# One trunk layer with a top-4-of-32 MoE: expert blocks of 128 and 64 slots in native fp32 in place of 128-slot blocks in split fp32r

## The edit

The experts are ranked by their number of tokens (experts 0 and 1 are held at the front). The first 16 get a block of 128 slots each, the last 16 a block of 64; blocks come in quads of 128, 128, 64 and 64. Tokens beyond an expert's capacity go to overflow blocks, and the number of quads is rounded up, so that any overflow adds a whole quad. The rounding and the subtraction of the weights, of the rows and of the hidden rows are gone: TensorE reads the raw chunks with fp32 operands, one matmul where there were three. A block of 64 slots puts the even 512 columns of the output on partitions 0 to 63 and the odd ones on 64 to 127, as two matmuls with 64 weight columns each, issued in turn. The ring has 16 raw chunks, four of which (the last) wait until the router is through; a chunk is loaded again when all four groups of matmuls have passed the one 16 before it. TensorE reads the table ahead of its first w1. The diff, cut to its core:

```diff
+QUAD = (P, P, DH, DH)
+NBIG = E * QUAD.count(P) // len(QUAD)
+SMALL = DH
+NPIN = 2
+ROWS = sum(QUAD)
+ROW_OF = [sum(QUAD[:j]) for j in range(len(QUAD))]
+MAXO = 18
+MAXQ = (E + 2 * MAXO) // len(QUAD)
+MAXB = MAXQ * len(QUAD)
...
+RING = 16
+QCH = 48
...
+        ring = [raw[:, i, :] for i in range(4)] + [ring_c[:, i, :] for i in range(2)]
+        ring += [ring_b[:, i, :] for i in (1, 4, 2, 5, 0, 3)] + [ring_d[:, i, :] for i in range(4)]
...
+            def load(u, n, src, k):
+
+                slot = ring_slot(n)
+                if isinstance(u, int) and u == 0 and n < RING:
+                    if n < NRAW:
+                        sp_.wait_ge(chunk_read, N_RAW1 - NRAW + n + 1)
+                    elif n == 4:
+                        sp_.wait_ge(mix_ok, 2)
+                    elif n == 6:
+                        sp_.wait_ge(chunk_used, N_SPL1 - 2)
+                    elif n == 8:
+                        sp_.wait_ge(chunk_used, N_SPL1)
+                    elif n == 12:
+                        sp_.wait_ge(arena_free, 1)
                 else:
-
-                    sp_.wait_ge(chunk_read, read_up_to(i, q - (NRAW if isinstance(i, int) and i == 0 and q < NRAW
-                                                               else ERAW)))
-                dst = raws[slot] if k == 1 else raws[slot].rearrange("p (k n) -> p k n", k=k)
-                sp_.dma_start(dst, src).then_inc(raw_full[slot], 16)
+                    for g in used:
+                        sp_.wait_ge(g, chunks_to(u, n - RING))
+                dst = ring[slot] if k == 1 else ring[slot].rearrange("p (k n) -> p k n", k=k)
+                sp_.dma_start(dst, src).then_inc(ring_full[slot], 16)
...
-            def split_expert(i, q):
-
-                act.wait_ge(raw_full[raw_slot(q)], raw_use(i, q))
...
-                act.copy(his[spl_slot(q)], raws[raw_slot(q)]).then_inc(hi_ready, 1)
...
+            def copy_x(b, kind):
                 act.wait_ge(x_turned, b + 1)
-                act.copy(xT_hi[:, :, :], ps[:, 6:8, :].rearrange("p b (k n) -> p (b k) n", n=P)).then_inc(xT_hi_ok, 1)
-
-            def hidden_hi(b):
+                src = ps[:, 6:8, :].rearrange("p b (k n) -> p (b k) n", n=P)[:, :, 0:kind]
+                act.copy(xT_e[:, 0:KT * kind].rearrange("p (k n) -> p k n", n=kind), src).then_inc(xTe_ok, 1)
+
+            def copy_hidden(b, kind):
                 act.wait_ge(hid_turned, b + 1)
-                act.copy(hidT_hi[:, :, :], ps[:, 6:8, :].rearrange("p b (k n) -> p (b k) n", n=P)).then_inc(hidT_hi_ok, 1)
...
-            def lo_expert(i, q):
...
-                dve.tensor_tensor(los[spl_slot(q)], raws[raw_slot(q)], his[spl_slot(q)].bitcast(F32),
-                                  ALU.subtract).then_inc(chunk_read, 1)
...
+            dve.scalar_tensor_tensor(out=key_col[0:E, :], in0=ps[0:E, 3, 0:1], scalar=float(E),
+                                     in1=kb_col[0:E, :], op0=ALU.mult, op1=ALU.add)
+            step(dve.scalar_tensor_tensor(out=key_row[:, :], in0=cnt, scalar=float(E), in1=kb_row[:, :],
+                                          op0=ALU.mult, op1=ALU.add))
+            dve.tensor_scalar(key_lt[0:E, :], key_row[0:E, :], key_col[0:E, 0:1], None, ALU.is_lt).then_inc(order_in, 1)
+
+            dve.wait_ge(order_ok, 1)
+            place = ps[:, 2, 0:E]
+            step(dve.tensor_scalar(is_small[:, :], place, float(NBIG), None, ALU.is_ge))
+            dve.tensor_scalar(cap_row[:, :], is_small[:, :], float(SMALL - SLOTS), float(SLOTS), ALU.mult, ALU.add)
...
+            dve.tensor_scalar(over[:, 0, :], over[:, 3, :], 0.0, None, ALU.is_gt)
...
+            dve.tensor_scalar(nq_i[:, :], over[0:1, 1, E - 1:E], float(2 * (E // 4 - 1) + 1), None, ALU.add)
...
+            dve.tensor_scalar(expert_of[0:1, MAXB + 1:MAXB + 2], nq_i[:, :], 1, None, ALU.logical_shift_right)
...
+            def swiglu(u, j):
+                b, kind = 4 * u + j, QUAD[j]
+                w = D * kind // P
+                for g in used:
+                    dve.wait_ge(g, chunks_to(u, (w1_at(j) if j > 0 or isinstance(u, int) else -W2C) + W1C - 1))
+                dve.tensor_scalar(gate_c[:, 0:w], psf[:, 0:w], LIMIT, None, ALU.min).then_inc(gate_ok, 1)
+                dve.tensor_scalar(up_c[:, 0:w], psf[:, w:2 * w], LIMIT, -LIMIT, ALU.min, ALU.max).then_inc(up_ok, 1)
...
-            def w_chunk(i, q, bank0, banks, a_hi, a_lo, ktiles, width, last_):
-
-                pe.wait_ge(hi_ready, used_up_to(i, q))
-                pe.wait_ge(chunk_read, read_up_to(i, q))
-                hi, lo = his[spl_slot(q)], los[spl_slot(q)]
-                for n, k in enumerate(ktiles):
-                    for a, w in ((a_hi, hi), (a_hi, lo), (a_lo, hi)):
-                        for b in range(banks):
-                            o = n * width + b * 512
-                            ins = mm(ps[:, bank0 + b, :], a[:, k, :], w[:, o:o + 512], start=False,
-                                     stop=last_ and k == ktiles[-1] and a is a_lo, skip_group_check=True)
-                ins.then_inc(chunk_used, 1)
-
...
+            def w1_run(u, j):
...
+                x_k = xT_e[:, 0:KT * kind].rearrange("p (k n) -> p k n", n=kind)
+                for c_ in range(W1C):
+                    n = c_ + (w1_at(j) if j > 0 or isinstance(u, int) else -W2C)
+                    pe.wait_ge(ring_full[ring_slot(n)], ring_count(u, n))
+                    w = ring[ring_slot(n)]
+                    for q in range(4):
+                        if kind == P:
+                            out_, cols = ps[:, q, :], slice(q * 512, (q + 1) * 512)
+                        else:
+                            side, part = q % 2, q // 2
+                            out_ = ps[DH * side:DH * side + DH, part, :]
+                            cols = slice(part * D + side * 512, part * D + side * 512 + 512)
+                        mm(out_, x_k[:, c_, :], w[:, cols], start=False, stop=c_ == W1C - 1,
+                           skip_group_check=True).then_inc(used[q], 1)
+
+            def w2_run(b, kind, u, n0):
...
+                h_k = hidT[:, 0:KT * kind].rearrange("p (k n) -> p k n", n=P)
                 for c_ in range(W2C):
+                    n = n0 + c_
+                    pe.wait_ge(ring_full[ring_slot(n)], ring_count(u, n))
+                    w = ring[ring_slot(n)]
+                    for half in range(2):
+                        k = 2 * c_ + half
+                        for q in range(2):
+                            cols = slice(half * D + q * 512, half * D + q * 512 + 512)
+                            if kind == P:
+                                out_, lhs = ps[:, 4 + q, :], h_k[:, k, :]
+                            else:
+                                out_ = ps[DH * q:DH * q + DH, 4, :]
+                                lhs = h_k[:, k % 4, DH * (k // 4):DH * (k // 4) + DH]
+                            mm(out_, lhs, w[:, cols], start=False, stop=k == KT - 1,
+                               skip_group_check=True).then_inc(used[2 * half + q], 1)
...
+            def step_of(u, j):
+                b = 4 * u + j
+                w1_run(u, j)
+                turn_x(b + 1)
+                if not isinstance(b, int) or b >= 1:
+                    w2_run(b - 1, QUAD[j - 1], u, w2_at(j - 1))
+                turn_hidden(b, QUAD[j])
...
+            nq = pe.value_load(expert_of[0:1, MAXB + 1:MAXB + 2], min_val=E // 4 - 1, max_val=MAXQ - 1) + 1
+            for j in range(len(QUAD)):
+                step_of(0, j)
+            with pe.Fori(1, nq) as u:
+                for j in range(len(QUAD)):
+                    step_of(u, j)
+            w2_run(4 * nq - 1, QUAD[3], nq, -W2C)
```

More of the change, by code:

```diff
@@ L89, with w1_at, w2_at, ring_slot @@
 N_ADA_END = max(n for n, s in enumerate(STREAM) if s[0] == "ada") + 1
[L90 to L119, removed]
+assert QCH == len(QUAD) * EC and QCH % RING == 0
+def w1_at(j):
+    return EC * j - W2C if j > 0 else 0
+def w2_at(j):
+    return EC * (j + 1) - W2C + W1C
+def ring_slot(n):
+    return n % RING
+def ring_count(u, n):
+    before = N_RAW1 // NRAW if ring_slot(n) < NRAW else 0
+    return 16 * (before + n // RING + 1) + u * (16 * QCH // RING)
+def chunks_to(u, n):
+    return u * QCH + (n + 1)
 def job_chunks(j):
@@ L263, in trunk_layer @@
         over = R("over", [P, 4, E])
+        key_row = R("key_row", [P, E])
+        key_col = R("key_col", [P, 1])
+        key_lt = R("key_lt", [P, E], BF16)
+        rank_i = R("rank_i", [P, E], I32)
+        even_i = R("even_i", [P, E], I32)
+        is_small = R("is_small", [P, E])
+        cap_row = R("cap_row", [P, E])
+        blk_row = R("blk_row", [P, E])
         slot4 = R("slot4", [P, TOPK, NT])
@@ L276, in trunk_layer @@
         r_val = R("r_val", [P, TOPK, NT * E])
-        assert R.pos <= c0
-        K = Region(F.pos + (ERAW - NRAW) * CW * 4 + 2 * D * 4)
+        assert R.pos <= c0 and 12 * 1024 + 4 * E * E <= 24 * 1024
+        top = limit - 2 * CW * 4
```

(223 more changed lines are left out.)

294 lines of the change are left out of this document (114 added, 180 removed).

## The computation

```python
D_MODEL, SEQ, N_EXPERTS, TOP_K, D_EXPERT = 1024, 512, 32, 4, 1024    # all float32
...
def clamped_swiglu(hh):
    gate, up = jnp.split(hh, 2, axis=-1)
    gate = jnp.minimum(gate, SWIGLU_LIMIT)
    up = jnp.clip(up, -SWIGLU_LIMIT, SWIGLU_LIMIT)
    return gate * jax.nn.sigmoid(SWIGLU_ALPHA * gate) * (up + 1.0)

def moe_ffn(h, w_router, b_router, w1, b1, w2, b2):
    logits = (h @ w_router + b_router).astype(jnp.float32)
    top_logit, top_e = lax.top_k(logits, TOP_K)
    top_w = jax.nn.softmax(top_logit, axis=-1)
    # each of the 512 * 4 (token, expert) pairs:
    #   y = clamped_swiglu(h[tok] @ w1[e] + b1[e]) @ w2[e] + b2[e], summed with top_w per token
...
x = x + gt_m * rms_norm((g_sb * y_sb + g_ca * y_ca) @ w_out, g_post_mix)   # attention part, unchanged
h2 = rms_norm(x, g_pre_ffn) * (1.0 + sc_f) + sh_f
x = x + gt_f * rms_norm(moe_ffn(h2, ...), g_post_ffn)
```

## Baseline

| what | before |
|---|---|
| median (lowest to highest) of 3 runs | 1819.36 us (1819.22 to 1822.24) |
| span of the profiled execution | 1817.5 us |
| TensorE busy, instructions | 1690.1 us (93%), 7471 |
| VectorE, ScalarE busy | 1372.4 us (76%), 1086.2 us (60%) |
| HBM read, written | 502.59 MB, 30.16 MB: 293 GB/s over the span |
| weight chunk loads of the experts | 256 + 128, 1024.0 KB each |
| block results stored | 32, 512.0 KB each |
| chain that ended last | PE 79% (the expert matmuls of L1718: 51%), DVE 8%, ACT 6%, DMA 2% |

### Profiler output for the unedited kernel

The page is one execution under the profiler, slowest core; times in us unless marked ns, Lnnn a source line. Parts: engine busy times, 40 slices in busy tenths (PEclk is TensorE's granted clock), DMA queues, the critical chain, the costliest instruction groups (busy, mean ns, idle before and its releaser), DMA issues.

```text
span 1817.5 us, 22430 instructions
## 1 busy us (share of the span) xinstructions
PE 1690.1 (93%) x7471; PEld 1318.3 (73%) x7471; DVE 1372.4 (76%) x970; ACT 1086.2 (60%) x805; POOL 138.0 (8%) x221
## 2 busy tenths in 40 slices
PE   3999999999948999999999999999999999999960
PEld 3888666688737777777777777777777777777750
DVE  6742234344677889898898988989889898889956
ACT  4322567632325666776667766676666766767732
POOL 2000000001210000000000000000000000000005
PEclk8999799999969999999999999999999999999985
DMA  9864411023536899999989999899998999989936
GB/s 355 327 230 139 168 64 59 6 94 140 221 140 244 331 368 353 352 360 380 375 338 359 368 374 368 339 364 363 368 378 339 363 364 370 369 346 364 365 119 227
DMA packets 112530, 524.84 MB, mean 289 GB/s; under 512 B 15103, under 2 KB 15151, under 8 KB 76463
## 3 DMA queue, kind: packets, MB, share of 16 engines
q1 hardware_dynamic: 94640, 459.32, 65.4%
q0 software_dynamic: 13200, 48.28, 7.3%
q10 hardware_dynamic: 4658, 16.80, 2.3%
HBM read 502.59 MB, written 30.16 MB: 293 GB/s over the span
## 4 chain that ended last, share of the span: by engine, by line
PE 79%; DVE 8%; ACT 6%; issue 3%; DMA 2%; ACTq 1%; POOL 0%; SPq 0%; DVEq 0%; POOLq 0%
PE ps L1718 51%; PE ps L1452 6%; PE ps L1454 6%; PE ps L1453 6%; DVE w_lo L1205 4%; PE ps L1705 3%; ACT w_hi L876 3%; ACT y_out L937 2%; PE ps L1592 1%; PE ps L1618 1%; PE ps L1607 1%; PE ps L1746 1%; PE ps L1546 1%; DMA raw<-in_w_ada 1%; PE ps L1557 1%
## 5 line engine op out<-in xcount | busy, mean ns | idle before, releaser
L1205 DVE TENSOR_TENSOR w_lo<-raw,w_hi 128x2048 fp32r<-128x2048 f32 x192 | 431.4, 2287 | 30.6 <-ACT w_hi L876 23.2
L876 ACT CAST w_hi<-raw 128x2048 fp32r<-128x2048 f32 x192 | 360.4, 1908 | 51.6 <-PE ps L1718 37.6
L1205 DVE TENSOR_TENSOR w_lo<-raw_more,w_hi 128x2048 fp32r<-128x2048 f32 x96 | 219.9, 2290 | 46.1 <-ACT w_hi L876 46.1
L876 ACT CAST w_hi<-raw_more 128x2048 fp32r<-128x2048 f32 x96 | 183.0, 1906 | 85.0 <-PE ps L1718 66.0
L1718 PE MATMUL ps<-w_hi,xT_hi 128*128 128x512 f32 x768 | 218.4, 406 | 1.9
L1718 PE MATMUL ps<-w_lo,xT_hi 128*128 128x512 f32 x768 | 211.7, 397 | 0.0
L1718 PE MATMUL ps<-w_hi,xT_lo 128*128 128x512 f32 x768 | 211.0, 396 | 0.0
L1205 DVE TENSOR_TENSOR lo_more<-raw,hi_more 128x2048 fp32r<-128x2048 f32 x64 | 146.5, 2290 | 56.4 <-ACT hi_more L876 56.3
L1718 PEld LDWEIGHTS ps<-w_hi,xT_hi 128*128 128x128 f32 x768 | 140.3, 189 | 56.2 <-DVE w_lo L1205 14.9
L1718 PEld LDWEIGHTS ps<-w_lo,xT_hi 128*128 128x128 f32 x768 | 145.1, 189 | 35.6
L1718 PEld LDWEIGHTS ps<-w_hi,xT_lo 128*128 128x128 f32 x768 | 144.6, 188 | 35.5
(11 more groups left out here) (293 smaller groups left out, 2756.8 us busy)
## 6 DMA issues: line engine op xcount, KB each, us to landing
raw<-in_w_e SPq DMA_DIRECT2D x256, 1024.0 KB, 7.8
raw_more<-in_w_e SPq DMA_DIRECT2D x128, 1024.0 KB, 7.8
raw<-in_w_ada SPq DMA_DIRECT2D x24, 1024.0 KB, 7.5
expert_rows<-y_out ACTq DMA_DIRECT2D x32, 512.0 KB, 7.8
raw<-in_w_in SPq DMA_DIRECT2D x12, 1024.0 KB, 6.2
raw<-in_w_gate SPq DMA_DIRECT2D x8, 1024.0 KB, 5.1
raw<-in_w_out SPq DMA_DIRECT2D x4, 1024.0 KB, 5.1
x_in<-in_x POOLq DMA_DIRECT2D x4, 512.0 KB, 9.4
```

The source lines that it names most:

```text
L876: act.copy(his[spl_slot(q)], raws[raw_slot(q)]).then_inc(hi_ready, 1)
L1205: dve.tensor_tensor(los[spl_slot(q)], raws[raw_slot(q)], his[spl_slot(q)].bitcast(F32), ALU.subtract).then_inc(chunk_read, 1)
```

## Measured

Slower: a run takes 2.5% more time than it did.

| | before | after |
|---|---|---|
| median (lowest to highest) of 4 runs | 1819.45 us (1819.22 to 1822.24) | 1863.86 us (1861.21 to 1866.95) |
| ratio, 95% interval | | 1.0246 (1.0229 to 1.0263), slower |
| span of the profiled execution | 1817.5 us | 1861.7 us |
| first bias matmul of the experts | 539.98 us | 556.15 us |
| end of the last w2 | 1764.7 us | 1810.3 us |

From the page of the changed kernel: the first lines of its parts 1 and 2, the issues of weight chunks (their counts add up to 432, where before there were 384), and then, from the fuller view of its DMA issues, the stores of the block results (out<-in, engine, count, size, median us to landing).

The account below looks back on a forecast made before the run. TensorE was taken to set the expert stage's pace, with DMA a near second. Cheaper blocks (74 us) and the start (2 us) gave 1819 - 74 - 2 = 1743 us; the forecast was 1742 us, range 1700 to 1850.

Parts of the forecast that it names:

- the number of blocks in the sum: Expert stage: 32 blocks, at a mean of 35.3 us against 37.6, making 74 us less.
- the strongest way to the other side: Expert stage: a lighter expert exceeds 64 tokens, adding 4 x 35.3 = 141 us, about 1880 us; slower overall had chance 0.24.
- The cost of a large block: Expert block of 128 slots: 48 fp32 matmuls of about 0.89 us, 42.7 + 3.9 = 46.6 us.
- The pairs of half width: Expert block of 64 slots: 24 matmul pairs run together, 21.4 us plus about 2.6 for the rest, 24 us.
- DMA: Expert stage: weights and rows need 378 GB/s, with a limit near 390, so it stays just behind TensorE.
- The start of the experts: Ahead of the expert blocks: early chunks save perhaps 8 us, ranking and the table wait give back about 6.
- The 8 us: Start of the expert stage: what chunks loaded ahead were to save, perhaps 8 us.
- The sum for 32 blocks: Whole kernel: 1819 - 74 - 2 = 1743 us, with a few us possible either way from waits or the last block.

## Afterwards

### Why the prediction was wrong: a ninth quad of blocks

**The main cause of the outcome is four more blocks (a quad of 128, 128, 64 and 64 slots), 137 us.** The kernel became slower, 1863.86 us for 1819.45 us, although each block became cheaper. It ran 36 blocks where 32 would do. With experts 1 and 2 held at the front of the ranking in place of 0 and 1, and nothing else changed, 32 blocks were run and the kernel took 1727.35 us, 5.1% below the kernel before. The pair of runs also shows who overflowed. With 1 and 2 held, the 16 large blocks take in every expert that has more than 64 tokens; with 0 and 1 held they do not. The two differ only in whether expert 0 or expert 2 is held, so expert 0 has at most 64 tokens, and held in a large block it pushed exactly one expert with more than 64 into a small one. No expert has more than 128 (the kernel before ran 32 blocks of 128), so at most 64 tokens were over, which is one overflow block. The rounding to whole quads made four blocks of it, each with 12 MiB of weights to stream, and three of them hold no tokens.

**The step that failed** is the number of blocks in the sum. The prediction counted 32 blocks, that is, it took it that no expert in a small block goes beyond 64 tokens, and put a ninth quad as the strongest way to the other side, at about 1880 us. That was the case that occurred: 36 blocks, 1863.86 us. The profile before gave no ground for the choice: 32 stores say only that no expert has more than 128 tokens. What was at hand and was not used is that 512 x 4 pairs over 32 experts are 64 for each, so that the small block is exactly the mean load, and that two places of the large blocks are given without regard to load.

**The cost of a large block** was forecast at 46.6 us from fp32 matmuls of 0.89 us (the reading given with it, 1.77 us per 1000 columns, would make 0.91 us for 512); they took 0.862 us, and a run with all blocks of 128 slots gave 45.1 us a block. That this alone is dearer than three fp32r products was right: that run took 2060.15 us. The Trainium skill, FP8 and Floating Point Precision, section TensorE Precision Notes, states that true fp32 takes four passes through the array. This case comes near it: 0.862 us against 0.234 us for an fp32r matmul of the same 512 columns (four start 0.93 us apart in the kernel before), a ratio of 3.7, where three products by the split cost 0.70 us.

**The pairs of half width** run together, as forecast. A small block's w1 took 13.9 us for 32 matmuls, as long as 16 of full width, and a small block as a whole about 23.6 us (half of 137.4 - 2 x 45.1) where 24 were forecast. With both halves written to the same partitions, which leaves out a part of the output, the kernel took 2054.77 us instead of 1727.35 us. The Trainium skill, TensorE: Matmul & The Clock Gate, section Part 3: Packing small matmuls, states that matmuls at different tile positions run at the same time in one array. This case agrees, with all the gain of two: 0.868 us a pair against 0.862 us for one matmul of full width.

**DMA** was forecast to stay just behind TensorE, with a limit near 390 GB/s. It did stay behind: in a quad TensorE had no idle time while DMA moved 390 GB/s, and from 900 to 1300 us the queue that issues the chunks waited 287 us for TensorE to free a place. The limit was put too low: half a quad moved 403 GB/s, whole slices of the page (47 us) 417, and the kernel before had already moved 418 GB/s from 620 to 640 us.

**The start of the experts** was forecast to come out about even: 6 us lost to the ranking and the wait for the table, 8 us won by chunks loaded ahead. The first bias matmul came 16.2 us later. The ranking cost 3.7 us of it. The other 12.5 us were in no term: the copies that fill rows for possible overflow grew from 8.4 to 14.2 MB, and the bias tile of the attention's third head, issued behind them, took 34.3 us to land where it took 12.5 us. With 7.9 MB of filling the tile landed in 10.4 us and the changed kernel took 1849.46 us, 14.4 us less, of which nearly all was won ahead of the router. The 8 us were mostly not there to be won: from 540 to 600 us TensorE is idle for 4.8 us in the kernel before, and that is the wait for VectorE's part of the first block, which the changed kernel has as well (4.9 us). Beyond the even pace of its blocks, the expert stage takes about 18 us before (1224.7 - 32 x 37.7, the pace by the bias matmuls at 650.82 and 1706.41 us, 28 blocks apart) and 15 us in the changed kernel with 32 blocks.

**The sum for 32 blocks** was 1742 us, against 1727.35 us measured with experts 1 and 2 held. Its profiled execution is 92.7 us shorter than that of the kernel before: the blocks make -107 us (8 x 137.4 - 32 x 37.7) where -74 were forecast, the later first bias matmul +19 where +6 were, what the stage takes beyond the pace of its blocks -3 where the chunks loaded ahead were to give -8, and the end stage -2 where nothing was. So its nearness is in part luck: an error of 33 us in the price of the blocks was half hidden by 18 us in the start.

What stays open: with the same 14.2 MB of filling, the kernel with experts 1 and 2 held reaches the router's logits at 523.62 us and the changed kernel at 520.73, and why is not known. What the two mends together give (experts 1 and 2 held, and less filling) was not run; by the sum it would be about 1713 us, an estimate from 1727.35 - 14.4. Nor was the filling moved to another place.

### What to carry to other kernels

Where the amount of work is decided by data at run time and rounded up, price the next step of the rounding first, and ask which data the profile really shows: here one light expert held in a large block cost 137 us and turned a 5% gain into a 2.5% loss. Matmuls with 64 output partitions can be paired on the two halves of the partitions and cost one (0.868 us a pair here for 0.862); this pays where rows are few, while fp32 in place of a three-product split costs more if nothing else changes. Traffic that only guards against a rare case is best kept small, or put where nothing short waits behind it (only the first was run here).

### What was not expected of the hardware

- A transfer of a bias tile that lands in a median of 3.0 us took 34.3 us behind nine copies of 1.5 MB issued 11 us earlier by the same engine, 12.5 us behind four of 2 MB, 17.9 us behind five of 2 MB (in the kernel with all blocks of 128 slots), and 10.4 us behind five of 1.5 MB.
- Every one of the expert matmuls now signals a semaphore, where before one in 12 did, and they follow at 0.862 us. No run here has the same fp32 matmuls without these signals, so what they cost is not shown beyond that.
- DMA's share does not follow its rate in proportion. With all blocks of 128 slots the busy view has (clock, share and GB/s stand at the end)

```profile
1000.00:1500.00 500.00, 500.00 (x1308) 231.58 (x1307) 52.86 (x44) 43.95 (x44) 40.76 (x66) 1.00 0.85 302
```

and the changed kernel, in the half of a quad with w1 of the large blocks,

```profile
975.11:1042.42 67.31, 67.31 (x193) 30.23 (x192) 6.12 (x6) 4.69 (x7) 5.17 (x8) 1.00 1.02 403
```

Dividing rate by share gives 355 GB/s from the first and 395 from the second. Neither is a limit, as the kernel before has a stretch with

```profile
620.00:640.00 20.00, 20.00 (x90) 15.82 (x89) 18.79 (x10) 13.70 (x8) 0.70 (x2) 1.00 1.02 418
```

So a limit worked out from a share below 1 came out too low here, by 15% from a share of 0.85.
